# Queries and keys of a dilated attention turned by transposing transfers instead of by TensorE

## The diff under test

The six turns of TensorE in each layer are gone. ScalarE packs each normalised job into two planes of 16 bits, a transposing transfer turns them, and VectorE joins the planes: for queries straight into `dil_q` with two strided copies, one for each plane, for keys into `probs_t`, from where ScalarE copies them to `dil_k` with the weight. The query weights are multiplied into the key weights once per layer, so queries need no weight. The jobs share the plane buffers and their semaphores with the probabilities: 6 + 9 rounds of pack, transfer and join per layer, each waiting for the one before. The eviction sorts rows by block of 128 columns.

```diff
+        def dil_job(j, l):
+            return At(j + 1, l, 2 * DIL_GROUPS + UNITS_LAYER)
+        def unit_job(u, l):
+            return dil_job(2 * DIL_GROUPS + u, l)
+        DIL_SWAP_AT = (22, 32, 36, 40, 44, 48)
+        LAYER_SWAPS = {At(LAYER_AT, l, LAYER_TILES) + 52 + 15 * u // 4: unit_job(u, l)
+                       for l in range(LAYERS) for u in range(UNITS_LAYER)}
+        LAYER_SWAPS.update({At(LAYER_AT, l, LAYER_TILES) + at: dil_job(j, l)
+                            for l in range(LAYERS) for j, at in enumerate(DIL_SWAP_AT)})
 ...
 # sync: before the transfer of weight tile t
-                if t in UNIT_SWAPS:
-                    sp.wait_ge(probs_packed, UNIT_SWAPS[t])
+                if t in LAYER_SWAPS:
+                    sp.wait_ge(planes_packed, LAYER_SWAPS[t])
                     sp.dma_start_transpose(swapped.rearrange("p (b s) -> p b s", s=P), planes[:, :]
-                                           ).then_inc(probs_swapped, 16)
+                                           ).then_inc(planes_swapped, 16)
 ...
 # scalar
                 def dil_evict(j):
-                    if j >= 2:
-                        act.wait_ge(dil_turned, At(j - 1, l, 6))
                     if j == 1:
                         act.wait_ge(lora_turned, At(1, l, 1))
-                    act.activation(z, pair(fill_of(1 + j)), ACT.Copy).then_inc(act_freed, 1)
+                    if j >= 2:
+                        act.wait_ge(planes_packed, dil_job(j - 2, l))
+                    act.activation(sorted_rows(norm[:, (j + 1) % 2, :]),
+                                   pair(fill_of(1 + j)).rearrange("p t (f s) -> p t f s", s=P), ACT.Copy
+                                   ).then_inc(act_freed, 1)
 ...
-                def dil_copy(j):
-                    act.wait_ge(dil_turned, At(j + 1, l, 6))
 ...
-                    act.activation(dst, turned, ACT.Copy, scale=gain).then_inc(dil_copied, 1)
+                def planes_pack(job, words):
+                    if job > 1:
+                        act.wait_ge(planes_joined, job - 1)
+                    act.activation(by_plane(planes), by_word(words.bitcast(U16)), ACT.Copy).then_inc(planes_packed, 1)
+                def dil_pack(j):
+                    act.wait_ge(dil_normed, At(j + 1, l, 6))
+                    planes_pack(dil_job(j, l), norm[:, (j + 1) % 2, :])
+                def key_gain(j):
+                    act.wait_ge(planes_joined, dil_job(j, l))
+                    g = j - DIL_GROUPS
+                    dst = dil_k[:, 4 * g:4 * g + 4, :]
+                    turned = probs_t.rearrange("p (f s) -> p f s", f=4)
+                    if g:
+                        dst = dst.rearrange("p f (r a) -> p f r a", r=STRIDE)
+                        turned = turned.rearrange("p f (a r) -> p f r a", r=STRIDE)
+                    act.activation(dst, turned, ACT.Copy, scale=lp[:, L_DK + g:L_DK + g + 1]).then_inc(dil_copied, 1)
 ...
-                    if c == 4:
-                        dil_copy(1)
 ...
-                    if 5 <= c <= 8:
-                        dil_copy(c - 3)
+                    if 7 <= c <= 9:
+                        key_gain(c - 4)
+                    if 4 <= c <= 8:
+                        dil_pack(c - 3)
 ...
                         dil_evict(1)
-                        dil_copy(0)
+                        dil_pack(0)
                         dil_square(1)
 ...
 # vector
-                step.mark(dve.tensor_scalar(lp[:, L_DQ:L_DQ + 3], lp[:, L_DQ:L_DQ + 3], HEAD ** -0.5, None, ALU.mult))
+                step.mark(dve.scalar_tensor_tensor(lp[:, L_DK:L_DK + 3], lp[:, L_DQ:L_DQ + 3], HEAD ** -0.5,
+                                                   lp[:, L_DK:L_DK + 3], ALU.mult, ALU.mult))
 ...
+                def dil_join(j):
+                    dve.wait_ge(planes_swapped, 16 * dil_job(j, l))
+                    if j >= DIL_GROUPS:
+                        dve.wait_ge(values_ready, At(UB, l, UNITS_LAYER))
+                        if j > DIL_GROUPS:
+                            dve.wait_ge(dil_copied, At(j - DIL_GROUPS, l, 3))
+                        dve.tensor_copy(by_word(probs_t.bitcast(U16)), by_plane(swapped)).then_inc(planes_joined, 1)
+                        return
+                    dst = dil_q[:, 4 * j:4 * j + 4, :].rearrange("p f s -> p (f s)").bitcast(U16)
+                    dst = dst.rearrange("p (f r a h) -> p h f r a", f=8, r=STRIDE, h=2)
+                    src = swapped.rearrange("p (h f a r) -> p h f r a", h=2, f=8, r=STRIDE)
+                    for h in range(2):
+                        ins = dve.tensor_copy(dst[:, h], src[:, h])
+                    ins.then_inc(planes_joined, 1)
                 for c in range(1, LAYER_CHUNKS + 2):
                     t = chunk_at(base, c)
                     u = c - 9
                     if c > 1:
                         refill(t)
+                    if 4 <= c <= 9:
+                        dil_join(c - 4)
 ...
 # tensor
-                def turn_dil(j):
-                    pe.wait_ge(dil_normed, At(j + 1, l, 6))
 ...
-                    for f in range(4):
-                        for tok in range(TOK):
-                            ins = turn(wide(4, 1024)[:, f * SEQ + tok * P:f * SEQ + (tok + 1) * P],
-                                       z[:, tok, f * P:(f + 1) * P])
-                    ins.then_inc(dil_turned, 1)
 ...
-                        if 5 <= c <= 7 and q == 1 or c == 8 and q == 0:
-                            turn_dil(c - 3)
                         if c == 8 and q == 1:
                             pe.wait_ge(mla_ready, At(1, l, 1))
+                            pe.wait_ge(up_copied, At(2, l, 2))
                             turn_mla(0)
-                            pe.wait_ge(dil_copied, At(6, l, 6))
                             turn_mla(1)
 ...
-                    if c in (2, 3):
-                        turn_dil(c - 2)
```

More of the change, by code:

```diff
@@ L490, in block_program @@
         probs_dve = sem("probs_dve")
-        probs_packed = sem("probs_packed")
-        probs_swapped = sem("probs_swapped")
-        probs_joined = sem("probs_joined")
+        planes_packed = sem("planes_packed")
+        planes_swapped = sem("planes_swapped")
+        planes_joined = sem("planes_joined")
         values_ready = sem("values_ready")
@@ L537, in block_program @@
         dil_normed = sem("dil_normed")
-        dil_turned = sem("dil_turned")
         dil_copied = sem("dil_copied")
@@ L1095, in _, with sorted_rows @@
                 UB = len(UNITS1)
+                def sorted_rows(v):
+                    return v.rearrange("p (f t s) -> p t f s", f=4, t=TOK)
                 def dil_evict(j):
-                    z = norm[:, (j + 1) % 2, :].rearrange("p (t n) -> p t n", t=TOK)
-                    if j >= 2:
-                        act.wait_ge(dil_turned, At(j - 1, l, 6))
                     if j == 1:
                         act.wait_ge(lora_turned, At(1, l, 1))
-                    act.activation(z, pair(fill_of(1 + j)), ACT.Copy).then_inc(act_freed, 1)
+                    if j >= 2:
[3 more added lines that the diff above has]
+                                   ).then_inc(act_freed, 1)
                 def dil_square(j):
-                    z = norm[:, (j + 1) % 2, :].rearrange("p (t n) -> p t n", t=TOK)
                     if j:
@@ L1112, in dil_square @@
                     act.wait_ge(*freed(fill_of(1 + j), l))
-                    act.activation(probs[:, :].rearrange("p (t n) -> p t n", t=TOK), z, ACT.Square
-                                   ).then_inc(dil_squares, 1)
-                def dil_copy(j):
-                    act.wait_ge(dil_turned, At(j + 1, l, 6))
[L1119 to L1126, removed]
+                    act.activation(probs[:, :], norm[:, (j + 1) % 2, :], ACT.Square).then_inc(dil_squares, 1)
@@ L1127, in dil_copy @@
                         dst = dst.rearrange("p f (r a) -> p f r a", r=STRIDE)
                         turned = turned.rearrange("p f (a r) -> p f r a", r=STRIDE)
-                    act.activation(dst, turned, ACT.Copy, scale=gain).then_inc(dil_copied, 1)
+                    act.activation(dst, turned, ACT.Copy, scale=lp[:, L_DK + g:L_DK + g + 1]).then_inc(dil_copied, 1)
                 def probs_pack(u):
                     act.wait_ge(probs_normed, At(UNITS1_BY_DVE + u + 1, l, UNITS_LAYER))
-                    if unit_count(u, l) > 1:
-                        act.wait_ge(probs_joined, unit_count(u, l) - 1)
@@ L1136, in probs_pack @@
-                    act.activation(by_plane(planes), by_word(probs.bitcast(U16)), ACT.Copy).then_inc(probs_packed, 1)
+                    planes_pack(unit_job(u, l), probs[:, :])
                 for c in range(1, LAYER_CHUNKS + 2):
@@ L1864, in probs_join @@
                 def probs_join(u):
-                    dve.wait_ge(probs_swapped, 16 * unit_count(u, l))
+                    dve.wait_ge(planes_swapped, 16 * unit_job(u, l))
```

(19 more changed lines are left out.)

## The program it belongs to

```python
h = rmsnorm(x, norm_g)
proj = h @ w_in
(a_b, a_c, a_x, a_z, c_q, c_kv, k_pe, b_z, dq, dk, dv, c_z, gate_pre) = jnp.split(proj, SPLIT_POINTS, axis=-1)
...
# latent attention: q, k from c_q, c_kv; norm, then rotation of the last 32 of 96 columns
q = jnp.concatenate([q[..., :MLA_NOPE], apply_rope_2(q[..., MLA_NOPE:], cos, sin)], axis=-1)
k = jnp.concatenate([k[..., :MLA_NOPE], apply_rope_2(k[..., MLA_NOPE:], cos, sin)], axis=-1)
o_b = causal_block_attention(...)
...
# dilated attention: 3 groups x 8 heads x 64 columns
dq = rmsnorm(dq.reshape(B, S, DIL_GROUPS, DIL_HEADS, DIL_HEAD_DIM), dil_q_norm_g[:, None, :])
dk = rmsnorm(dk.reshape(B, S, DIL_GROUPS, DIL_HEADS, DIL_HEAD_DIM), dil_k_norm_g[:, None, :])
for gi, (window, dilation) in enumerate(DIL_PATTERNS):      # (128, 1), (512, 4), (2048, 16)
    o_g, lse_g = dilated_group_attention(dq[:, :, gi], dk[:, :, gi], dv[:, :, gi], slopes[gi],
                                         dilation, window // dilation)
```

## Where the time went without the edit

| | |
|---|---|
| time, median of 3 (lowest to highest) | 1280.6 us (1280.23 to 1280.94) |
| the profiled execution: time / span | 1281.22 us / 1279.4 us |
| TensorE matmul busy | 1273.8 us (100%) |
| VectorE busy | 903.1 us (71%) |
| ScalarE busy | 764.8 us (60%) |
| GpSimd busy | 87.1 us (7%) |
| granted TensorE clock, mean | 1.00 |
| share of the chain that ended last, on TensorE | 92% |
| stretch 625 to 730 us (layer 0, jobs and latent attention): TensorE / VectorE / ScalarE / GpSimd busy | 105.00 / 72.25 / 70.99 / 31.82 us |

### One profiled run, no edit

The page is one execution under the profiler, slowest core; times in us unless marked ns, Lnnn a source line. Parts: engine busy times, 40 slices in busy tenths (PEclk is TensorE's granted clock), DMA queues, the critical chain, the costliest instruction groups (busy, mean ns, idle before and its releaser), DMA issues.

```text
span 1279.4 us, 17875 instructions
## 1 busy us (share of the span) xinstructions
PE 1273.8 (100%) x7124; PEld 1080.9 (84%) x7124; DVE 903.1 (71%) x1032; ACT 764.8 (60%) x1008; POOL 87.1 (7%) x77
## 2 busy tenths in 40 slices
PE   9999999999999999999999999999999999999999
PEld 7888888987778888888888999888888889998887
DVE  6577556687978755557668578966876767688575
ACT  6676545568746566645766765654467667556441
POOL 0000000000001000000343000000012620000000
PEclk9999999999999999999999999999999999999999
DMA  9676637542476876654565666576657565558562
GB/s 343 236 286 230 216 109 250 166 126 78 142 246 206 272 224 208 205 186 147 179 201 164 198 183 196 173 224 180 199 181 230 153 217 190 158 157 231 181 197 82
DMA packets 119298, 248.03 MB, mean 194 GB/s; under 512 B 62000, under 2 KB 62128, under 8 KB 119088
## 3 DMA queue, kind: packets, MB, share of 16 engines
q1 hardware_dynamic: 116400, 238.06, 58.1%
q10 hardware_dynamic: 2816, 8.84, 2.0%
HBM read 232.19 MB, written 1.05 MB: 182 GB/s over the span
## 4 chain that ended last, share of the span: by engine, by line
PE 92%; DVE 4%; ACT 2%; DMA 1%; issue 1%; POOL 0%; SPq 0%; ACTq 0%; another core or an unknown queue 0%; POOLq 0%; DVEq 0%
PE psum L2064 23%; PE psum L2085 23%; PE psum L2065 23%; PE psum L2070 5%; PE psum L2117 5%; PE psum L2071 5%; PE psum L2132 3%; PE psum L2263 2%; DMA raw<-weights 1%; PE psum L2517 1%; DVE w_lo L1295 1%; PE psum L2363 1%; PE psum L2503 0%; ACT w_hi L678 0%; DVE y_lo L1295 0%
## 5 line engine op out<-in xcount | busy, mean ns | idle before, releaser
L1295 DVE TENSOR_TENSOR w_lo<-raw,w_hi 128x1024 fp32r<-128x1024 f32 x219 | 265.3, 1221 | 136.0 <-ACT w_hi L678 134.5
L678 ACT ACTIVATE w_hi<-raw 128x1024 fp32r<-128x1024 f32 x219 | 229.4, 1055 | 137.7 <-PE psum L2085 90.6
L2064 PE MATMUL psum<-w_hi,x_hi 128*128 128x512 f32 x552 | 217.6, 394 | 0.3 <-ACT w_hi L678 0.3
L2065 PE MATMUL psum<-w_hi,x_lo 128*128 128x512 f32 x552 | 214.7, 389 | 0.0
L1295 DVE TENSOR_TENSOR y_lo<-raw,y_hi 128x1024 fp32r<-128x1024 f32 x139 | 168.8, 1221 | 59.0 <-ACT y_hi L678 58.1
L678 ACT ACTIVATE y_hi<-raw 128x1024 fp32r<-128x1024 f32 x139 | 146.2, 1055 | 71.8 <-PE psum L2085 37.6
L2085 PE MATMUL psum<-w_lo,x_hi 128*128 128x512 f32 x552 | 170.0, 389 | 0.0
L2064 PE MATMUL psum<-y_hi,x_hi 128*128 128x512 f32 (+1 forms) x376 | 148.0, 394 | 0.0
L2065 PE MATMUL psum<-y_hi,x_lo 128*128 128x512 f32 (+1 forms) x376 | 146.3, 389 | 0.0
L2064 PEld LDWEIGHTS psum<-w_hi,x_hi 128*128 128x128 f32 x552 | 103.8, 188 | 23.6 <-issue 2.6
L2085 PEld LDWEIGHTS psum<-w_lo,x_hi 128*128 128x128 f32 x552 | 103.7, 188 | 21.7 <-DVE w_lo L1295 0.4
(11 more groups left out here) (225 smaller groups left out, 2306.4 us busy)
## 6 DMA issues: line engine op xcount, KB each, us to landing
raw<-weights SPq DMA_DIRECT2D x406, 512.0 KB, 4.3
probs<-weights SPq DMA_DIRECT2D x8, 512.0 KB, 5.3
probs_t<-weights SPq DMA_DIRECT2D x8, 512.0 KB, 5.5
arena<-gains ACTq DMA_DIRECT2D x7, 512.0 KB, 4.5
arena<-gate_bias ACTq DMA_DIRECT2D x2, 1536.0 KB, 7.7
norm<-x_feat SPq DMA_DIRECT2D x4, 256.0 KB, 5.5
res<-x SPq DMA_DIRECT2D x2, 512.0 KB, 8.3
arena<-lru_w ACTq DMA_DIRECT2D x1, 1024.0 KB, 5.2
```

The source lines that it names most:

```text
L678: act.activation(slot(t)[0], raw_place(t), ACT.Copy).then_inc(hi_ready, 1)
L1295: dve.tensor_tensor(lo, raw_place(t), hi.bitcast(F32), ALU.subtract).then_inc(lo_ready, 1)
L2064: pe.matmul(out_, l_hi, r_hi, start=start, stop=False, skip_group_check=skip)
L2065: pe.matmul(out_, l_lo, r_hi, start=False, stop=False, skip_group_check=skip)
```

## A guess before measuring

TensorE sets the pace. Per layer it comes 4.7 us earlier, waits about 7.8 for the rotation, so ends 3 later; ScalarE adds about 1.5: +4.5 per layer, +9 us in all, 1289.5 us, range 1276 to 1297.

## Measured

Slower: a run takes 0.92% more time than it did.

The changed kernel takes 1292.36 us (median of 4, 1292.16 to 1293.16) against 1280.77 us before: slower by 0.9%, ratio 1.0092 with a 95% interval of 1.0075 to 1.011.

The account below looks back on a forecast made before the run.

Parts of the forecast that it names:

- these two gates: Per layer, TensorE's wait for VectorE's rotation makes it end 3 us later; ScalarE's work behind it adds about 1.5 us.
- The turns on TensorE were worth 9.5 us: TensorE: six turns per layer at 0.79 us each; removing twelve saves 9.5 us, 4.7 per layer.
- The rotation had 0.65 us of slack and would come near 703 us: VectorE's chain ended at 699.38 us, needed at 700.03; now near 703, wanted at 695.3, so TensorE waits about 7.8 us.
- Three joins in VectorE's chain cost 6.2 us, and an earlier start gives 2.5 back: VectorE, before sums of jobs 3, 4, 5: two query joins at 2.4 us, one plain at 1.35; about 2.5 returned.
- The chain's waits for GpSimd, 2.79 and 1.06 us, give nothing back: In VectorE's chain to the rotation: these waits cannot absorb the joins, since GpSimd starts only after those sums.
- Behind the rotation ScalarE's copy and pack hold TensorE 1.5 us per layer: ScalarE: key copy waiting for another join, then a 1.90 us pack, precede the copy TensorE needs; about 1.5 us more.
- The strongest rival: From the follow-ups, not the forecast; no chance given: transfers slow weight stream and jobs; removing them would give 1281 to 1285.

## Afterwards

### Why the prediction was right

The main cause of the loss is that TensorE stands 8.1 us in layer 0 and 7.5 us in layer 1 before its turns of the rotated queries and keys of the latent attention (the latent turns), which VectorE finishes at a time of its own. Against the kernel before, this makes TensorE begin the first pair of latent turns 2.6 us later in layer 0 and 2.0 us later in layer 1, the removed work already counted. The rest of the loss lies right behind: the second pair begins 3.0 us further behind the first than before in each layer, since ScalarE must wait for one more join, copy the keys and pack before it copies the first pair. The prediction said 1289.5 us, slower, by these two gates; the kernel took 1292.4 us. The mechanism held; several terms of the sum were off, and not all in the same direction.

- *The turns on TensorE were worth 9.5 us.* They were worth a little more: TensorE came to the wait about 5.7 us earlier per layer, not 4.7. The 0.79 us for each turn leave out that the first product behind it is followed at 0.32 us (688.02 to 688.34 in the kernel before) where others follow at 0.23; for six turns that is 0.5 of the 0.9 us, and the rest stays open. The time could not be kept: with the turns cut out of the kernel before and nothing added, it took 1278.6 us, 2.1 us less. And with 5.4 us of dead turns per layer (nothing reads their result) put into the wait of the changed kernel, its profiled execution had a span of 1290.9 us against 1290.5. Its four executions took 1292.8 to 1296.2 us, so the fill was not free in all of them.
- *The rotation had 0.65 us of slack and would come near 703 us.* It ended at 702.54 us, against 699.38 before, when the turns that need it began at 700.03. The wait is this sum: 5.7 us that TensorE came earlier, less 0.65 us of slack, and 3.2 us that the rotation came later, 8.2 us; 8.13 were measured. So five eighths of the wait are the gain itself, turned into standing time, and only the rest is the price of the new work.
- *Three joins in VectorE's chain cost 6.2 us, and an earlier start gives 2.5 back.* Both terms were too large, and a third was missing. A pair of strided query copies takes 1.41 us, not 2.4: I took the rate of an operation with two inputs (1.23 us for 1024 elements) for a copy with one. The Trainium skill ("VectorE: DVE Perf Modes", "What auto-detection actually checks") says that an operation with a single source, from SBUF to SBUF, can take two results per cycle where the outermost sizes are even, while unit steps are asked for the packing of 16-bit values alone; the trace agrees, with a median of 0.76 us for each strided copy of 1024 elements. The joins were 1.41 + 1.41 + 1.34 = 4.2 us; most of the first was paid by the earlier start, since the sum behind it came at 664.33 us against 664.07; and the third waited 1.0 us for its transfer (0.4 in layer 1), which stood behind ScalarE's pack, which stood behind the second join. The rotation came 3.2 us later, so about 2.0 us were given back, not 2.5; no row stood behind the 2.5. That the rotation ended so near to the forecast 703 us is partly luck: joins put 2.0 us too dear stood against a wait of 1.0 us left out and 0.5 us too much given back. With the joins cut to an eighth, and packs and transfers kept, the rotation ended 3.0 us earlier and the kernel took 1283.9 us, 8.5 less.
- *The chain's waits for GpSimd, 2.79 and 1.06 us, give nothing back.* The first stayed (3.08 us). The second was gone, but in its place VectorE waited 1.74 us for a split (the rounding of a weight tile) that stood behind ScalarE's key copy and pack; the norm came 6.36 us behind the sum of the last job (691.22 to 697.58), against 6.30 before (688.12 to 694.42). So the forecast holds in the amount, while the wait was no longer GpSimd's.
- *Behind the rotation ScalarE's copy and pack hold TensorE 1.5 us per layer.* This was the term most undersized. The waits seen in the trace are 0.65 and 1.3 us, but the second pair of turns began 7.58 us behind the first in both layers, where it was 4.55 before: 3.0 us per layer. Behind the rotation stood VectorE's join, then ScalarE's key copy of 1.25, pack of 1.91 and split of 1.05 us, and only then the copy. The prediction had counted the copy's wait and the pack at about half of this. With key copy and pack moved behind the latent copies the kernel took 1290.35 us, 2.0 less, and this wait was gone.
- *What the prediction did not have: the clock.* The grant fell while TensorE stood (mean 0.66 over the wait), was 0.50 in the 3.4 us behind it, the lower of its two levels (1.2 against 2.4 GHz), and rose again under work. The sixteen turns behind the wait took 3.30 us instead of 1.67 in layer 0, and the products up to 707.55 us some 0.6 us more; in layer 1 the turns took 3.21 us. The Trainium skill ("TensorE: Matmul & The Clock Gate", "What's actually happening") describes the same two levels, half rate after idle time and full rate after busy time; the trace agrees. In the changed kernel this cost was hidden behind ScalarE: with dead turns in the wait the grant stayed at 1.00 in layer 1, the turns took 1.71 us, and the second pair still began 7.58 us behind the first. It showed where ScalarE no longer held TensorE: with key copy and pack moved, the distance was still 7.13 and 6.49 us, 2.6 and 1.9 more than the 4.55 before, without a wait between. The two overlap, so neither removed alone gives back the 3.0 us.
- *The sum closes.* Per layer the prediction had 3 us to the first pair and 1.5 us behind it, 4.5; measured were 2.6 + 3.0 + 0.2 = 5.8 us in layer 0 and 2.0 + 3.0 + 0.2 = 5.2 in layer 1. In TensorE's own rows of layer 0: 5.7 us earlier, 8.3 us from the last product to the turns (the wait and its edges), 1.6 + 0.6 us of slow clock, 0.8 us before the second pair (0.65 of it the wait) and 0.2 us in it: again 5.8 us later. Both layers together are 11.0 us, against 11.1 us of span.

The strongest rival, that the transposing transfers slow the weights or the jobs, fell: without the twelve transfers the kernel took 1290.9 us, 1.5 less, about the 1.0 and 0.4 us that VectorE waited for them directly. That it is the place of the wait in TensorE's order, and not the amount of work, was shown by moving the latent turns behind one more tile of products: same work, 1286.9 us, 5.5 less.

What stays open: why the kernel with the filled wait varied by 3.4 us between executions; how much ScalarE's packs and key copies cost inside VectorE's chain (with the joins cut, the rotation still ended 1.9 us later than with the turns merely taken out, 699.51 against 697.64); and how far a version with the joins outside the chain would come, which wasn't tried.

### What to carry to other kernels

Before work is taken off the busiest engine, look for the next hand-over from a slower chain and its slack: here TensorE was 100% busy, but VectorE's chain was done only 0.65 us before TensorE needed it, so some ten microseconds less of TensorE, at no price at all, were worth 2.1. Then place the replacement work outside that chain: VectorE at 71% had room in the mean, but three joins stood in its chain to the result that TensorE waits for, and cutting them brought this result 3.0 us forward. Look at the gate behind the hand-over too: when two causes end at nearly the same time, here ScalarE's queue and TensorE's slow clock, taking one away shows only the difference. If the hand-over can't come earlier, give the busy engine something useful ahead of it, as the one tile moved ahead of the wait did for 5.5 us.

### What the runs showed of the hardware

- An idle stretch can cost more than itself: after 8.1 us without work, sixteen turns of 128 columns took 3.30 us instead of 1.67, at a granted clock of 0.50; after 4.9 us without work (joins cut) the row of the sixteen turns also lasted 3.65 us, against 1.91 before. With 5.4 us of dead turns put into the wait and 3.4 us of idle time left, the grant was 1.00 through the idle time, 0.77 in the 2.3 us of turns behind it and 0.51 in the next 2.4 us; with 2.2 us of idle time left, in layer 1, it stayed at 1.00.
- On VectorE a copy of 1024 16-bit elements that steps by two elements on both sides took 0.76 us, one of 2048 that steps by two on the written side alone took 1.33 to 1.35 us, and an operation with two inputs on 1024 elements of 32 bits 1.22 us.
- A transposing transfer of 512 KB took a median of 3.7 us to landing among the weights of the kernel before and 4.2 us in the kernel after, with 7.4 us at worst; a transfer issued at 682.61 us, of which VectorE's join came at 689.99 us, made the only direct wait for a transfer in layer 0.
